# The third feed-forward block of a two-layer diffusion backbone: input products in seven block products instead of eight

**Profiler page.** The page is one execution under the profiler, slowest core; times in us unless marked ns, Lnnn a source line. Parts: engine busy times, 40 slices in busy tenths (PEclk is TensorE's granted clock), DMA queues, the critical chain, the costliest instruction groups (busy, mean ns, idle before and its releaser), DMA issues.

```text
span 2641.1 us, 39459 instructions
## 1 busy us (share of the span) xinstructions
PE 2548.9 (97%) x14907; PEld 2219.9 (84%) x14907; DVE 1418.7 (54%) x2144; ACT 807.8 (31%) x1183; POOL 441.5 (17%) x524
## 2 busy tenths in 40 slices
PE   6999999999899999999999999999799998999999
PEld 6888888888788888888788888888789986788887
DVE  6788666224678857872522222222777775433332
ACT  1333223222533323331322112211455553322221
POOL 2022112001212111120100000001477761000000
PEclk6899999999899999999999999999899999899999
DMA  6355443221055544542122212122111101233232
GB/s 219 108 149 162 137 120 111 64 66 54 17 159 151 156 120 142 143 130 67 39 62 64 74 54 62 57 79 57 49 31 41 48 16 57 72 95 103 87 104 87
DMA packets 363023, 238.58 MB, mean 90 GB/s; under 512 B 6769, under 2 KB 361682, under 8 KB 362962
## 3 DMA queue, kind: packets, MB, share of 16 engines
q1 hardware_dynamic: 361120, 237.00, 30.9%
q10 hardware_dynamic: 1842, 0.77, 0.1%
HBM read 235.65 MB, written 2.10 MB: 90 GB/s over the span
## 4 chain that ended last, share of the span: by engine, by line
PE 89%; DVE 5%; issue 2%; ACT 2%; POOL 1%; DMA 0%; SPq 0%; ACTq 0%; DVEq 0%; POOLq 0%
PE pu L999 73%; PE pv L1210 5%; PE pu L1007 4%; DVE h_lo L1583 1%; PE pu L1247 1%; DVE xn L1575 1%; PE pu L1228 1%; PE pv L1238 1%; PE pv L1075 1%; POOL sqa L533 1%; PE pu L1334 1%; DVE mx L1682 1%; ACT h_hi L790 0%; DVE a L1701 0%; DVE w_lo L1454 0%
## 5 line engine op out<-in xcount | busy, mean ns | idle before, releaser
L999 PE MATMUL pu<-h_hi,w_hi 128*128 128x512 f32 x2384 | 665.0, 347 | 2.1 <-DVE w_lo L1454 1.8
L999 PE MATMUL pu<-h_hi,w_lo 128*128 128x512 f32 x2384 | 662.4, 346 | 0.0
L999 PE MATMUL pu<-h_lo,w_hi 128*128 128x512 f32 x2384 | 662.2, 346 | 0.0
L1454 DVE TENSOR_TENSOR w_lo<-w_raw,w_hi 128x1024 fp32r<-128x1024 f32 (+1 forms) x250 | 354.6, 1419 | 385.0 <-ACT w_hi L656 376.7
L656 ACT ACTIVATE w_hi<-w_raw 128x1024 fp32r<-128x1024 f32 (+1 forms) x250 | 284.9, 1140 | 720.1 <-PE pu L999 673.4
L999 PEld LDWEIGHTS pu<-h_hi,w_hi 128*128 128x128 f32 x2384 | 377.8, 188 | 63.1 <-DVE w_lo L1454 2.2
L999 PEld LDWEIGHTS pu<-h_hi,w_lo 128*128 128x128 f32 x2384 | 377.8, 188 | 59.5
L999 PEld LDWEIGHTS pu<-h_lo,w_hi 128*128 128x128 f32 x2384 | 377.3, 188 | 59.2
L1471 DVE SCALAR_TENSOR_TENSOR ada_acc<-ada_raw,cs,ada_acc 128x384 f32<-128x384 f32 x588 | 337.3, 615 | 10.7 <-DVE ada_acc L1471 1.8
L999 PE MATMUL pu<-a_hi,w_hi 128*128 128x512 f32 x1100 | 305.6, 346 | 0.7
L999 PE MATMUL pu<-a_lo,w_hi 128*128 128x512 f32 x1100 | 304.9, 345 | 0.0
(11 more groups left out here) (205 smaller groups left out, 2969.3 us busy)
## 6 DMA issues: line engine op xcount, KB each, us to landing
w_raw<-in_ffn_w_in SPq DMA_DIRECT2D x176, 512.0 KB, 3.9
ada_raw<-in_ada_w SPq DMA_DIRECT2D x84, 768.0 KB, 4.7
w_raw<-in_ffn_w_out SPq DMA_DIRECT2D x64, 704.0 KB, 4.6
w_raw<-in_diff_w_qkv SPq DMA_DIRECT2D x24, 512.0 KB, 5.4
first_h<-in_ada_w SPq DMA_DIRECT2D x4, 1536.0 KB, 19.0
w_raw<-in_diff_w_o SPq DMA_DIRECT2D x8, 512.0 KB, 4.0
first_own<-in_ada_w SPq DMA_DIRECT2D x2, 1536.0 KB, 18.9
xstage<-in_x SPq DMA_DIRECT2D x4, 512.0 KB, 5.2
```

The costliest lines, as they stand in the source:

```text
L999: last = pe.matmul(banks(ch, s_), w[:, j, :], r[:, SEG[s_]], start=(j == 0 and i == 0), stop=(j == k - 1 and i == 2))
L1454: dve.tensor_tensor(w_lo[:, ch, 0:k * P], w_raw[:, ch, 0:k * P], w_hi[:, ch, 0:k * P].bitcast(F32), ALU.subtract).then_inc(split_ready[ch], 1)
```

**Old kernel.**

| | before |
|---|---|
| median of 3 runs | 2643.51 us (2642.15 to 2646.95) |
| the profiled execution | 2642.95 us, span 2641.1 us |
| TensorE, matmuls | 2548.9 us busy, 97% of the span, 14907 matmuls |
| VectorE | 1418.7 us, 54% |
| ScalarE | 807.8 us, 31% |
| granted TensorE clock, mean | 0.973 |

**Computes.**

```python
D_MODEL, D_FF, SEQ, CTX_LEN = 1024, 2816, 512, 256      # float32 throughout

def modulate(x, g, shift, scale):
    return rms_norm(x, g) * (1 + scale) + shift

def swiglu(h, w_in, w_out):
    gate, up = jnp.split(h @ w_in, 2, axis=-1)          # w_in: 1024 x 5632
    return (jax.nn.silu(gate) * up) @ w_out             # w_out: 2816 x 1024

def ffn_half_step(xs, md, k, g, w_in, w_out):
    h = modulate(xs, g, md[3 * k], md[3 * k + 1])
    return xs + 0.5 * md[3 * k + 2] * swiglu(h, w_in, w_out)

# layer i, latent and context tokens alike:
xl = ffn_half_step(xl, mod_l, 0, norm_g[i, 0], ffn_w_in[i, 0], ffn_w_out[i, 0])
```

**Change tried.** For chunks 3 to 21 of the third feed-forward block, gate and up weights of a chunk are taken as one matrix of 2 x 2 blocks (gate or up, by the two halves of the 1024 rows), the activations as 2 x 2 blocks too (halves of the rows, by halves of 384 tokens). Strassen's scheme, in Winograd's form, makes the four output blocks with seven block products instead of eight. Each block product has four row chunks, three passes, and 384 columns. VectorE forms four sums of weight blocks (T1 to T4) per chunk, and adds the products outside PSUM (U2, U3, C12, C21, C22); two pairs of products are accumulated in one bank, for which ScalarE first copies the earlier one out. The four sums of activations (S1 to S4) are formed beside the first three chunks, which are done as before. Weights come in quarters of 512 columns. The inner width is worked in four parts of 6, 6, 5 and 5 chunks instead of two of 11, each with all eight output units. The core of the diff (semaphores, buffers and ScalarE's own list for the parts are left out):

```diff
+BLK = 2
+BLK_WHOLE = 3
+BLK_PARTS = ((0, 6, 3, 0), (6, 6, 0, 3), (12, 5, 0, 9), (17, 5, 0, 14))
+BLK_PAIRS = BLK_WHOLE + OUT_PAIRS * len(BLK_PARTS)
+HN = NT // 2
+HK = DC // 2
+Q = HK * P
...
+        b_hi = sb("b_hi", [P, KP, NT], F32R, blk)
+        b_lo = sb("b_lo", [P, KP, NT], F32R, blk)
+        s_part = sb("s_part", [P, 5, HK, HN], F32R, blk)
+        s_skip = sb("s_skip", [P, 2 * NT], F32, blk)
+        s_last = sb("s_last", [P, HK, HN], F32R, blk)
+        p_held = sb("p_held", [P, 2, HN], F32, blk)
+        u_held = sb("u_held", [P, 2, HN], F32, blk)
+        t_last = sb("t_last", [P, Q], F32, blk)
+        wx_hi = sb("wx_hi", [P, Q], F32R, blk)
+        wx_lo = sb("wx_lo", [P, Q], F32R, blk)
...
+        P1, P6, P2, P5, P7, P3, P4 = range(7)
+        T1, T2, T3, T4 = range(4)
+        U2, U3, C12, C21, C22 = range(5)
+        BLK_HALF = (slice(0, HN), slice(HN, NT))
+        S1, S2, S3, S4 = range(4)
+        def raw_quarter(ch, b):
+            return w_raw[:, ch, b * Q:(b + 1) * Q]
+        t_buf = (w_raw[:, 0, 2 * Q:3 * Q], w_raw[:, 1, 2 * Q:3 * Q], t_last[:], w_raw[:, 1, 2 * Q:3 * Q])
+        w_source = {P1: raw_quarter(GATE, 0), P6: t_buf[T2], P2: raw_quarter(GATE, 1), P5: t_buf[T1], P7: t_buf[T3],
+                    P3: raw_quarter(UP, 1), P4: t_buf[T4]}
+        raw_of = {P1: 0, P2: 1, P3: 3}
+        sum_of = {P6: T2, P5: T1, P7: T3, P4: T4}
...
+        s_hi = (s_part[:, 0], s_part[:, 2], s_part[:, 4], h_hi[:, 0:HK, BLK_HALF[1]])
+        s_lo = (s_part[:, 1], s_part[:, 3], s_last[:], h_lo[:, 0:HK, BLK_HALF[1]])
...
+            def load_block():
+                wi = w_in[BLK // 2, BLK % 2].rearrange("(k p) (u n) -> p k u n", p=P, n=P)
+                wo = w_out[BLK // 2, BLK % 2].rearrange("(k p) (m n) -> p k m n", p=P, n=P)
+                def quarters(g, f):
+                    for ch, b in ((GATE, 0), (UP, 0), (UP, 1), (GATE, 1)):
+                        sp.wait_ge(blk_free[2 * ch + b], g + 1)
+                        sp.dma_start(raw_quarter(ch, b).rearrange("p (k c) -> p k c", k=HK),
+                                     wi[:, b * HK:(b + 1) * HK, ch * FC + f, :]).then_inc(blk_in[2 * ch + b], 16)
+                pair = PAIR_FFN[BLK]
+                for f in range(BLK_WHOLE):
+                    for ch in range(2):
+                        load_unit(ch, pair, wslot(w_raw, ch, DC), wi[:, :, ch * FC + f, :])
+                    pair += 1
+                for f0, kp, whole, g0 in BLK_PARTS:
+                    n = kp - whole
+                    for ch in range(2):
+                        sp.wait_ge(split_ready[ch], pair + 1)
+                    with sp.Fori(0, n) as i:
+                        quarters(g0 + i, f0 + whole + i)
+                    for c in range(4):
+                        sp.wait_ge(blk_free[c], g0 + n + 1)
+                    with sp.Fori(0, OUT_PAIRS) as m:
+                        for ch in range(2):
+                            load_unit(ch, pair + m, wslot(w_raw, ch, kp), wo[:, f0:f0 + kp, 2 * m + ch, :])
+                    pair += OUT_PAIRS
...
+            def block_w_hi(g, p, free=None):
+                if p in raw_of:
+                    act.wait_ge(blk_in[raw_of[p]], 16 * (g + 1))
+                else:
+                    act.wait_ge(blk_t, 4 * g + sum_of[p] + 1)
+                if free is None:
+                    act.wait_ge(blk_done, 7 * g + p - 6)
+                elif p != P3 and p != P4:
+                    act.wait_ge(unit_done[0 if p < P5 else 1], free)
+                act.activation(w_slot(w_hi, wx_hi, p), w_source[p], ACT.Copy).then_inc(blk_hi, 1)
+            def block_ahead_hi(g, pair, ch):
+                for p in ((P1, P6, P2), (P5, P7))[ch]:
+                    block_w_hi(g, p, pair + 1)
+            def block_silu(g, half):
+                if half == 0:
+                    act.wait_ge(blk_done, 7 * g + P2 + 1)
+                    act.activation(sil[:, BLK_HALF[0]], pu[:, 0, 0:HN], ACT.Silu).then_inc(blk_sil, 1)
+                else:
+                    act.wait_ge(blk_u, 5 * g + C21 + 1)
+                    act.activation(sil[:, BLK_HALF[1]], sil[:, BLK_HALF[1]], ACT.Silu).then_inc(blk_sil, 1)
+            def block_act_hi(g, f, half):
+                act.wait_ge(blk_prod, 2 * g + half + 1)
+                act.activation(b_hi[:, f, BLK_HALF[half]], prod[:, BLK_HALF[half]],
+                               ACT.Copy).then_inc(acthi_ready if half else blk_ahi, 1)
+            def block_hold(g, which, bank, p):
+                act.wait_ge(blk_done, 7 * g + p + 1)
+                act.activation(p_held[:, which, :], bank[:, 0:HN], ACT.Copy).then_inc(blk_held, 1)
+            def block_pair_act(g, f, first, nxt):
+                block_w_hi(g, P3, 0 if first else None)
+                if not first:
+                    block_silu(g - 1, 1)
+                block_w_hi(g, P4, 0 if first else None)
+                if not first:
+                    block_act_hi(g - 1, f - 1, 1)
+                block_hold(g, 0, pu[:, 0], P1)
+                if nxt is None:
+                    block_w_hi(g + 1, P1)
+                    block_w_hi(g + 1, P6)
+                else:
+                    act.wait_ge(blk_done, 7 * g + P6 + 1)
+                    split_hi(0, *nxt)
+                block_silu(g, 0)
+                if nxt is None:
+                    block_w_hi(g + 1, P2)
+                block_hold(g, 1, pu[:, 2], P5)
+                if nxt is None:
+                    block_w_hi(g + 1, P5)
+                    block_w_hi(g + 1, P7)
+                else:
+                    act.wait_ge(blk_done, 7 * g + P7 + 1)
+                    split_hi(1, *nxt)
+                block_act_hi(g, f, 0)
+            def block_sums_hi(jj):
+                for n, i in enumerate((S1, S3, S2)):
+                    act.wait_ge(blk_sum, 8 * jj + 5 + n)
+                    act.activation(s_hi[i][:, 2 * jj:2 * jj + 2], sums_at(i, jj), ACT.Copy).then_inc(blk_shi, 1)
...
+            def block_pe():
+                rows = (slice(0, HK), slice(HK, DC))
+                x_of = {P1: [t[:, rows[0], BLK_HALF[0]] for t in (h_hi, h_lo)], P2: [t[:, rows[1], BLK_HALF[0]] for t in (h_hi, h_lo)],
+                        P4: [t[:, rows[1], BLK_HALF[1]] for t in (h_hi, h_lo)], P6: (s_hi[S2], s_lo[S2]),
+                        P5: (s_hi[S1], s_lo[S1]), P7: (s_hi[S3], s_lo[S3]), P3: (s_hi[S4], s_lo[S4])}
+                bank_of = {P1: 0, P6: 1, P2: 0, P5: 2, P7: 3, P3: 2, P4: 3}
+                def product(g, p):
+                    pe.wait_ge(blk_w, 7 * g + p + 1)
+                    hi, lo = (w_slot(t, x, p).rearrange("p (k c) -> p k c", k=HK) for t, x in ((w_hi, wx_hi), (w_lo, wx_lo)))
+                    x_hi, x_lo = x_of[p]
+                    adds = p in (P2, P3, P4)
+                    for j in range(HK):
+                        for i, (w_, x_) in enumerate(((hi, x_hi), (hi, x_lo), (lo, x_hi))):
+                            last = pe.matmul(pu[:, bank_of[p], 0:HN], w_[:, j, :], x_[:, j, :], start=(not adds and j == 0 and i == 0),
+                                             stop=(j == HK - 1 and i == 2), skip_group_check=True)
+                    last.then_inc(blk_done, 1)
+                def block_pair(g, pair=None, sums=False):
+                    if pair is None:
+                        pe.wait_ge(blk_sil, 2 * g - 1)
+                    else:
+                        pe.wait_ge(psum_used[0], pair + 1)
+                    product(g, P1)
+                    if pair is None:
+                        pe.wait_ge(blk_u, 5 * g - 5 + U2 + 1)
+                    else:
+                        pe.wait_ge(psum_used[1], pair + 1)
+                    if sums:
+                        pe.wait_ge(blk_h, 6)
+                    product(g, P6)
+                    pe.wait_ge(blk_held, 2 * g + 1)
+                    product(g, P2)
+                    if pair is None:
+                        pe.wait_ge(blk_u, 5 * g - 5 + C12 + 1)
+                    product(g, P5)
+                    if pair is None:
+                        pe.wait_ge(blk_u, 5 * g - 5 + C21 + 1)
+                    product(g, P7)
+                    pe.wait_ge(blk_held, 2 * g + 2)
+                    if sums:
+                        pe.wait_ge(blk_h, 7)
+                    product(g, P3)
+                    pe.wait_ge(blk_u, 5 * g + U3 + 1)
+                    product(g, P4)
+                b = PAIR_FFN[BLK]
+                first_unit(FFN_NORM[1], b, True)
+                for f in range(1, BLK_WHOLE):
+                    for ch in range(2):
+                        unit(ch, b + f, DC, lambda j: h_hi[:, j], lambda j: h_lo[:, j], NT)
+                pair = b + BLK_WHOLE
+                for f0, kp, whole, g0 in BLK_PARTS:
+                    n = kp - whole
+                    block_pair(g0, pair, f0 == 0)
+                    with pe.Fori(1, n) as i:
+                        block_pair(g0 + i)
+                    last = f0 + kp == FC
+                    def out_pair(m):
```

(291 more changed lines are left out.)

11 lines of the change are left out of this document (7 added, 4 removed).

**Predicted.** The prediction took TensorE to bound the third FFN. It summed 2643.5 - 40 (fewer matmuls) + 8 (group stalls) + 4 (part ends) + 3 (activation sums) + 4 (tail) to 2624.5 us, range 2609 to 2643.

**Outcome.** About level: a run takes 0.31% less time than it did.

The changed kernel takes 2633.63 us (median of 6 runs, 2631.5 to 2638.13), the kernel before 2641.78 us on the same chip (6 runs); the ratio is 0.9969 with a 95% interval of 0.9958 to 0.998. That is 8.15 us less, where the forecast said 19 us less (21 us by its own terms).

What follows compares the result with a forecast made beforehand.

Steps and rivals of the forecast that it cites:

- the serial run: Third FFN, sixth product's end to next group's third: VectorE and ScalarE steps, about 6.7 us against 6.3 us; 8 us put.
- The limit is TensorE: Third FFN: chain of waits on TensorE for 516.32 us, 2940 matmuls of 384 columns on average, 0.1756 us each; rate stays.
- 228 matmuls fewer: Third FFN, 19 chunks: 84 matmuls of 384 columns instead of 96 each, worth 40 us at the unchanged rate.
- The eleven steps: VectorE and ScalarE between two groups: 0.5 to 0.6 us each, handovers about 0.19 us, about 6.7 us in all.
- The ends of the four parts: Four ends of groups in the third FFN: each waits for the last sum, 1 us each, 4 us together.
- The sums of the activations: Before the first group of the third FFN: they press on VectorE, costing 3 us.
- The shorter tail: Tail: 5 chunks instead of 11 hide the norm, closing context matmuls 15 instead of 33 a unit; about 4 us more show.
- The sum itself: Whole kernel: 2643.5 - 40 + 8 + 4 + 3 + 4, given as 2624.5 us.
- The way to be slower: Groups of the third FFN: serial chain stalls two products by 1.3 us each, 49 us back, 2665 us; slower chance 0.13.
- The rival explanation: Groups of seven: VectorE's throughput limits, about 12 us of work and handovers in 15.84 us; waits only move; no chance given.

Runs made afterwards that it cites:

- all four edits: Against the changed kernel: first product's copy moved ahead, 2619.57 us; three low parts over 32 columns, 2632.92 us; part-end waits split, 2627.42 us; copy and part-end changes together, 2612.62 us.

**Why the prediction was half right: the saving as forecast, the serial run mis-sized.**

The main cause of the small gain: the seven-product scheme took out its 40 us of matmuls, and about 30 us came back, some 27 us of them as waits of TensorE. The largest share, 13.6 us, lies at one place, the third product of a group of seven (without the very first group). The third product adds into the PSUM bank of the first, so it waits for ScalarE's copy of that bank, and in ScalarE's list the copy stood behind a step that waits for the previous chunk's last product on VectorE. With the copy moved ahead of that step, and nothing else, the kernel took 2619.57 us instead of 2633.63 us. The Trainium skill's page "Perfetto Trace Analysis", section "Tensor Engine Instruction (MATMUL, LD_WEIGHTS)", says that ScalarE, VectorE and GpSimd are strict first-in, first-out; the trace agrees, with a copy whose bank was ready at 1519.05 us and that started at 1521.39 us, after 1.29 us in which ScalarE was idle before the step ahead of it.

Point by point:

- The limit is TensorE, and a 384-column matmul costs 0.173 to 0.1756 us: right. Inside a group starts lie 0.1756 us apart, and with the copy moved 432 matmuls take 76.03 us.
- 228 matmuls fewer are worth 40 us: right. The counts are 14907 and 14679, and 228 x 0.1756 = 40.0 us. In the block of the profiled executions 9.5 us of that remained (566.63 to 557.14 us), so 30.5 us came back where 19 us were forecast.
- The serial run of VectorE and ScalarE steps, from one group's sixth product to the next group's third, stalls the third product, by 8 us in all: the right place and mechanism, and the step that failed by its size. It measured 13.6 us, and 14.5 us with the waits for the other copy, at the sixth product. The eleven steps were put at 6.7 us against 6.3 us of matmuls. The trace has 7.1 us from the first sum to the third product, and that sum starts 0.2 us after the next product has begun. A margin of 0.4 us so became 1.0 to 1.2 us in the settled groups (0.4 to 0.7 us in the other groups that waited). The 6.7 us were nearly all steps, eleven of 0.5 to 0.6 us; in the chain of waits the eleven steps make up only 4.8 us, as some of VectorE's overlap, and 2.3 us lie between them. Part of these are two places where VectorE waits for its own result before it hands a weight buffer back, 0.23 and 0.32 us.
- The ends of the four parts cost 1 us each: 1.4 to 1.5 us each, 5.8 us by the trace. With the first output unit made to wait for its own bank alone the kernel took 2627.42 us, 6.2 us less.
- The sums of the activations cost 3 us before the first group: 3.5 us by the trace, in the first group. There too the copy of the first product stands behind a step in ScalarE's list, the high part for the seventh product, whose sum of weights stands behind the last low part of the activation sums in VectorE's list. This is read from the trace; no run tests it.
- The shorter tail shows 4 us: 2.8 us as waits (1.0 us for the sum of squares, and 2.2 instead of 0.4 us ahead of the projection), and about 1.6 us more because matmuls ran at a lower clock there, told below.
- These waits make 14.5 + 5.8 + 3.5 + 2.8 = 26.6 us of the 30.5. By the distances of starts the rest is about 2.5 us of slower starts after the waits, 1.6 us of clock in the tail and 1.4 us in the first unit, less 1.7 us: the groups' 1596 matmuls start 0.1756 us apart, where the input units before ran at 0.1767 us (960 matmuls from 1316.19 to 1485.79). The 1.4 us lie in work that the change left as it was: the mean granted clock in the first unit was 0.73 after and 0.79 before.
- The sum itself was added wrongly: its terms give 2622.5 us, not 2624.5 us. The measured 2633.63 us lies in the range (2609 to 2643), but the gain was 8.15 us where 19 us, or 21 us by the terms, were forecast.
- The way to be slower, 1.3 us at two products a group, was half seen: one product a group, 1.0 to 1.2 us.

The rival explanation, that VectorE had too much work (61% of the span, but some 12 us in a group of 15.84), is ruled out for this kernel: with 1.5 us a group of its work taken away, off the serial run, the time was 2632.92 us, only 0.7 us less; and with the copy moved the settled groups ran without the wait though VectorE had all its work.

The Trainium skill's "Perfetto Trace Analysis", section "Identifying the Most-Contended Engine", calls the busy share of matmuls a poor measure of how near a kernel is to its roofline. The page of the profile agrees in part: it shows TensorE 97% busy before and 96% after, and its idle time grew by 22.7 us (92.2 to 114.9 us), where 30.5 us came back.

**What to carry to other kernels.**

When a faster scheme adds steps on other engines, add up the serial run from one product to the product that needs its result, with every wait of an engine for itself, and set it against the matmuls that lie between; a busy share of 61% did not show it here. On an in-order engine, look for a step that frees a PSUM bank standing behind a step that waits for another engine: here moving one line was worth 14 us, more than the whole change had brought. The same holds for a wait that stands for several buffers at once: waiting for the one bank that is written was worth 6 us.

**What the runs showed of the hardware.**

- After a wait the first distance between matmul starts is longer: 1506.15 to 1506.43, 0.28 us, against 0.176 us within a product; with the copy moved ahead the third product that did not wait began at 0.18 us (1502.21 to 1502.39). With some 25 waits in the block that is about 2.5 us, which a list of waits does not show.
- In the settled groups the waits of about 1 us cost no clock: from 1474.46 to 1521.99 us, with 45.02 us of 47.53 us busy, the granted clock was 1.00, the upper of the two levels, 2.4 GHz. Elsewhere it fell. In the tail, after a wait of 0.9 us for the norm's sum of squares, it was 0.50, the lower level of 1.2 GHz, from 1844.17 to 1847.58 us, and 256-column matmuls started 0.21 us apart instead of 0.12; before, it was 1.00 in the whole tail. After the 3.5 us wait in the first group the changed kernel kept its clock, but in the traces of all four edits it was 0.50 there: with the copy moved ahead from 1360.52 to 1363.93 us, with matmul starts 0.32 us apart. These are views by stretch, the changed kernel first, then the kernel with the copy moved (us, busy time of TensorE, weight loads, VectorE, ScalarE and GpSimd, granted clock, DMA share, GB/s):

```profile
1474.46:1521.99 47.53, 45.02 (x252) 44.07 (x253) 35.93 (x61) 20.43 (x40) 0.00 (x0) 1.00 0.23 66
1844.17:1847.58 3.41, 3.41 (x18) 3.41 (x17) 0.87 (x2) 1.79 (x2) 0.90 (x2) 0.50 0.00 0
```

```profile
1360.52:1363.93 3.41, 3.41 (x13) 3.41 (x12) 1.94 (x4) 0.89 (x2) 0.00 (x0) 0.50 0.75 220
```

- VectorE's subtraction of 32 columns took 0.19 us, of 512 columns 0.69 us.
